# Two-layer hybrid trunk on one core: sum of squares beside the modulation units, products ahead of the modulation, row work inside the projections

## The chip, the core and the metric

The kernel runs on one core of a Trainium2 chip. Five instruction streams work side by side and are held together by semaphores alone: TensorE (matmuls, PE in the profile, with its weight loads as PEld), VectorE (DVE), ScalarE (ACT), GpSimd (POOL) and SyncE (SP, which issues most DMAs). The metric is the device time of one execution in microseconds. A measurement is the median of several executions.

## The reference

Two layers over 384 tokens (128 of a prompt, 256 of a sample) of width 1024. Layer 0 runs an RG-LRU and a gated DeltaNet in parallel, layer 1 a gated linear attention; each layer ends with a mixture of 16 experts. Ahead of each mixer and each mixture stands a normalization whose scale and shift come from a conditioning vector:

```
mod = silu(c) @ ada_w + ada_b            # 6 x 1024: shift, scale, gate for mixer and experts
h   = x * rsqrt(mean(x * x) + 1e-6) * norm_g * (1 + scale) + shift
y, x_br, qkv, z, a_raw, b_raw = split(h @ w_in)
g    = -exp(a_log) * softplus(a_raw + dt_bias)   # decay of the gated delta rule, per head
beta = sigmoid(b_raw)
gc   = cumsum(g)                                 # within chunks, forward and backward
```

The RG-LRU takes `x_br` through a convolution of four taps, two gates per direction and a scan. The gated delta rule takes `q`, `k` and `v` through convolution and silu and uses `gc` and `beta` for its decays. The change concerns the first normalization (that of layer 0's mixer), the six lines above, and where the cumulated decays are computed. What is computed stays the same.

## The kernel before

Activations are kept with features on partitions: `xT`, `hT`, `normed` are 128 x 8 x 384. All data is fp32, so a matmul shows as two instructions. The weights come as units of 1 MB in a ring of six slots: SP waits until a slot is free, requests the next unit, and TensorE waits on the slot's `loaded` semaphore. Each engine's order of work is written out by hand, and every engine executes its own list in order; a wait stops all that stands behind it on that engine.

The opening runs so:

- SP requests the constants, `xT`, eight units of the modulation's weights (`ADA_FIRST`), the tail weights `tw`, and then the units of the projections, each after its slot has been freed.
- VectorE prepares small vectors. ScalarE makes the squares of `xT` in eight instructions into the space of `hT` (line 1367).
- TensorE multiplies each modulation unit when it has landed (`modulate`, line 617, four quarters of the array beside each other). After each pair of units VectorE copies a row block of 512 into `mrow` (line 1894). When all eight units are done, TensorE turns the four row blocks into columns in bank 7 (`turn_rows`, line 623, 32 instructions with two columns each), and then sums the squares over features by matmuls with ones (`mean_square(0)`, line 654, 16 instructions).
- VectorE adds the bias to the turned columns (`modulation`, line 1857) and makes the gains in two instructions. ScalarE makes the root from the sum as Ln and Exp (lines 1369 and 1371).
- In `norm(0)` VectorE multiplies `xT` by the root for eight parts k (line 1885). Each part then gets gain and shift (the affine): parts 0, 3 and 6 on VectorE (line 1881), the others on ScalarE (line 1381). Each affine waits for its own product.
- TensorE multiplies the tail weights (columns `a_raw` and `b_raw`, line 663) as soon as parts of `hT` come. ScalarE evaluates the tail in four instructions and adds 2 to `proj_read`, which permits TensorE the first two projection blocks.
- VectorE turns the tail into decay rows (`gR`, `lbR`, `psR`, `pt`, `gcR`; lines 1901 to 1919), in spaces of their own behind `shared`, then sets up head group 0 (13 small copies, 7 memsets; lines 1924 to 1935), and adds 1 to `group_start`, on which ScalarE waits before it requests the gate weights `lruw` (line 1399) and reads the first block.

Then come the 24 projection blocks of head group 0 (line 813, 16 instructions each, in banks 0 and 1 by turns). Block b + 2 waits until ScalarE has read block b. For blocks 0 to 15 ScalarE copies the bank into a padded row and makes the first tap of the convolution (lines 1464, 1465, 1468), and VectorE adds the three other taps (`conv`, lines 1948 to 1952). After the blocks 1, 4, 7 and 10 TensorE runs the gate matmuls of the RG-LRU (`gates`, line 677), ScalarE evaluates them (`lru_gates`, from line 1411, which waits for the scan before it by `lru_done`), VectorE makes factors one block later (`lru_factors`, lines 1959 to 1962) and scans two blocks later (`lru_scan`, lines 1966 to 1981). From block 6 on TensorE sums the squares of keys (`squares_sum`, line 689) that ScalarE made one block earlier (line 1438); the first of these also waits for `rows_ready`, the end of the row work. A second head group, the output projection, the experts, layer 1 and its experts follow.

Of the kernel before, what the change touches and what calls it, by code (L numbers as in the profile page):

```python
# [12 lines left out]
P = 128  # L13
# [139 lines left out]
def build(nc, ws, vec, const, x_in, rw_in, tail_in, tail2_in, w2_in, lruw_in, s_gdn, s_gla, y_out, st_lru, st_gdn,  # L153
# [7 lines left out]
    with ctx:  # L161
# [130 lines left out]
        tk.at[0] = shared  # L292
# [6 lines left out]
        assert tk.at[0] <= WORK, tk.at  # L299
# [305 lines left out]
        def _(pe):  # L605
# [14 lines left out]
            def turn_rows(out, rows, n):  # L620

                for m in range(n):
                    last = mm(out[:, 2 * m:2 * m + 2], rows[:, m * P:(m + 1) * P], cc("fold"), start=True, stop=True)  # L623
                last.then_inc(mod_turned, 1)

            for i in range(ADA_FIRST):
                n = i % RING
                pe.wait_ge(loaded[n], 16 * (1 + i // RING))
                modulate(n, bank[i // 2][:, (i % 2) * 256:(i % 2) * 256 + 256], range(KD)).then_inc(free[n], 1)
            for n in range(4):  # L630
                pe.wait_ge(mod_rows, n + 1)
                turn_rows(bank[7][:, 8 * n:8 * n + 8], mrow[:, 512 * n:512 * n + 512], 4)
# [26 lines left out]
            mean_square(0)  # L659
# [685 lines left out]
        def _(act):  # L1345
            A = act.activation
            act.wait_ge(const_loaded, 48)
# [8 lines left out]
            def norm(n):  # L1356
# [15 lines left out]
                if n < 4:  # L1372
                    sh = mod[n // 2][:, 24 * (n % 2):24 * (n % 2) + 8, :]
                    for k in NORM_ACT:
                        act.wait_ge(normed_done, 10 * n + k + 3)
                        for q, t0, tn in SEGS:
                            src, dst = normed[:, k, t0:t0 + tn], hT[:, k, t0:t0 + tn]
                            if n == 2 and q:
                                src = src.rearrange("p (r w) -> p w r", w=GRID_W)
                                dst = dst.rearrange("p (w r) -> p w r", w=GRID_W)  # L1380
                            last = A(dst, src, ACT.Identity, scale=gain[:, k, q:q + 1], bias=sh[:, k, q:q + 1])
                        last.then_inc(h_scalar, 1)
# [10 lines left out]
            act.sem_inc(proj_read, 2)  # L1393
# [432 lines left out]
        def _(dve):  # L1826
# [6 lines left out]
            link = line = step_counter(dve, prep)  # L1833
# [26 lines left out]
            def norm(n, permuted=False):  # L1860
# [7 lines left out]
                TS(gain, sc, 1.0, None, ALU.add).then_inc(normed_done, 1)  # L1868
                dve.wait_ge(normed_done, 10 * n + 1)
                TT(gain, gain, bc3(gn, 2), ALU.mult).then_inc(normed_done, 1)  # L1870
                dve.wait_ge(rstd_done, n + 1)

                def affine(k):

                    dve.wait_ge(normed_done, 10 * n + k + 3)
# [8 lines left out]
                for k in range(KD):  # L1884
                    TT(normed[:, k, :], xT[:, k, :], rstd, ALU.mult).then_inc(normed_done, 1)
                    if k - 1 in NORM_DVE:
                        affine(k - 1)
                dve.wait_ge(h_scalar, len(NORM_ACT) * (n + 1))

            dve.sem_inc(mod_read, 1)  # L1890
            for n in range(4):
                i = 2 * n + 1
                dve.wait_ge(free[i % RING], 2 + i // RING)
                V.tensor_copy(mrow[:, n * 512:(n + 1) * 512], bank[n][:]).then_inc(mod_rows, 1)
            dve.wait_ge(mod_turned, 4)
            modulation(0, bank[7], 0, 2 * ADA_FIRST)
            dve.wait_ge(mod_read, 2)
            norm(0)

            dve.wait_ge(tail_act, 5)  # L1900
            link(STT(tv_, tu, 0.0, tabs, ALU.max, ALU.add))
            link(TS(tv_, tv_, arow, -1.0, ALU.mult, ALU.mult))
            for g in range(HG):
                V.tensor_copy(gR[:, g, :], tv_[32 * g:32 * g + 8, :])
                link(V.tensor_copy(lbR[:, g, :], tv_[64 + 32 * g:64 + 32 * g + 8, :]))
            for g in range(HG):
                for c in range(NT):
                    sl = slice(c * P, (c + 1) * P)
                    link(V.tensor_tensor_scan(psR[:, g, sl], ones[0:8], gR[:, g, sl], 0.0, ALU.mult,
                                              ALU.add))  # L1910

            for g in range(HG):
                p3 = psR[:, g, :].rearrange("p (c t) -> p c t", t=P)
                g3 = gR[:, g, :].rearrange("p (c t) -> p c t", t=P)
                t3 = pt[:, g, :].rearrange("p (c t) -> p c t", t=P)
                link(V.tensor_copy(glR[:, g, :], p3[:, :, P - 1]))
                link(TT(t3, g3, bc3(glR[:, g, :], P), ALU.add))
                link(STT(pt[:, g, :], psR[:, g, :], -2.0, pt[:, g, :], ALU.mult, ALU.add))
                link(STT(gcR[:, g, :], pt[:, g, :], cc("bwd", rows=8), psR[:, g, :], ALU.mult, ALU.add))
            dve.sem_inc(rows_ready, 1)  # L1920

            for g in range(HG):
# [14 lines left out]

                link = step_counter(dve, conv_step)
# [154 lines left out]
                for b in range(24):  # L2093
                    if b - 1 in TOKENS_AT:
# [5 lines left out]
                            .then_inc(tr_read, 1)  # L2100
                    if b == SUM_LN[0] + 1:
                        key_rows()
# [513 lines left out]
```

## Time and profile before

| what | us |
|---|---|
| median of 3 runs (lowest, highest) | 1675.28 (1673.46, 1675.73) |
| the profiled execution | 1677.97 |
| its span on the core | 1676.2 |
| PE, PEld busy | 1478.8, 872.6 |
| DVE, ACT, POOL busy | 486.7, 478.9, 149.2 |
| mean granted clock of TensorE | 0.923 of full speed |

The profile is that of one execution. A timeline lists the instructions of an engine in order, merged where they follow each other; in brackets stands the idle time before an instruction and what ended it. The chain of waits follows the work that ended last backwards, at each step to what released it. A granted clock of 1.00 is 2.4 GHz, 0.50 is 1.2 GHz; values between are means over a stretch in which it changed.

### The profile page before, as it was taken

The page shows a single profiled execution, that of the slowest core. Times are in us where ns is not written, and L with a number is a line of the kernel's source. Part 1 is how long each engine was busy: PE and PEld are TensorE (multiplying, and loading weights), DVE is VectorE, ACT ScalarE, POOL GpSimd, SP SyncE. Part 2 cuts the span into 40 slices and gives each one's busy share as a digit, 9 for nine tenths or more (in the row PEclk, how much of TensorE's full clock was granted, in tenths as well). Part 3 has the DMA queues.
Part 4 walks back from the last instruction along what each step waited for, and adds up shares of the span by engine and source line. Part 5 has one row for each costly group of instructions (what it writes and reads, how often), then busy time and mean ns, then how long its engine had stood idle before and what let it go on. Part 6 is the DMA issues. An engine that isn't in the chain of part 4 may idle for free.

```text
span 1676.2 us, 18153 instructions
## 1 busy us (share of the span) xinstructions
PE 1478.8 (88%) x7056; PEld 872.6 (52%) x7056; DVE 486.7 (29%) x1216; ACT 478.9 (29%) x858; POOL 149.2 (9%) x206
## 2 busy tenths in 40 slices
PE   5799999899999989699999984999999599999965
PEld 3456568655557745354333324577775454333325
DVE  1465753256573310410000002643332500000003
ACT  1475423267523210311111112533331311111111
POOL 0000025000014100010000001033330100000000
PEclk7898998899897989899999997889999799999997
DMA  9221137931124740758999966003023659999952
GB/s 374 78 89 51 54 111 254 364 135 50 54 98 178 296 168 0 301 201 332 399 405 406 404 280 231 22 13 131 39 88 107 280 190 365 400 404 410 396 228 98
DMA packets 65465, 355.61 MB, mean 212 GB/s; under 512 B 7968, under 2 KB 8224, under 8 KB 28256
## 3 DMA queue, kind: packets, MB, share of 16 engines
q1 hardware_dynamic: 48032, 317.68, 48.1%
q10 hardware_dynamic: 13888, 24.13, 4.3%
q0 software_dynamic: 3456, 12.58, 2.0%
q8 instruction: 60, 0.98, 0.2%
q14 instruction: 29, 0.24, 0.0%
HBM read 332.86 MB, written 27.27 MB: 215 GB/s over the span
## 4 chain that ended last, share of the span: by engine, by line
PE 70%; DMA 11%; DVE 6%; ACT 6%; issue 3%; SPq 2%; ACTq 0%; POOL 0%; DVEq 0%; POOLq 0%
PE bank L813 13%; PE bank L1042 9%; DMA ring<-ws 6%; PE bank L1060 5%; PE bank L976 5%; PE bank L1093 5%; PE bank L1254 4%; DMA work<-ws 4%; PE bank L1105 3%; PE bank L617 2%; PE bank L1330 2%; PE bank L1265 2%; PE bank L1030 2%; PE bank L623 1%; PE bank L1275 1%
## 5 line engine op out<-in xcount | busy, mean ns | idle before, releaser
L813 PE MATMUL bank<-hT,ring 128*128 128x384 f32 x768 | 269.1, 508 | 3.9 <-ACTq L1393 3.9
L813 PEld LDWEIGHTS bank<-hT,ring 128*128 128x128 f32 x768 | 149.7, 199 | 104.6 <-issue 17.3
L1042 PE MATMUL bank<-ring,work 128*128 128x512 f32 x192 | 87.6, 608 | 10.7 <-DMA ring<-ws 10.5
L2343 DVE TENSOR_TENSOR work<-bank,work 128x512 f32<-128x512 f32 x12 | 8.3, 694 | 301.3 <-PE bank L1042 301.3
L976 PE MATMUL bank<-mix,ring 128*128 128x384 f32 x256 | 85.6, 499 | 6.8 <-DVE mix L2212 6.8
L1042 PE MATMUL bank<-work 128*128 128x512 f32 x192 | 85.5, 596 | 6.3 <-DMA work<-ws 6.1
L1254 PE MATMUL bank<-hT,ring 128*128 128x384 f32 x256 | 86.9, 500 | 2.0 <-ACT work L1687 1.4
L1060 PE MATMUL bank<-work 128*64 128x512 f32 x320 | 77.8, 597 | 5.9 <-DMA work<-ws 5.9
L617 PE MATMUL bank<-ring,small 128*32 128x256 f32 x768 | 55.2, 438 | 29.4 <-DMA ring<-ws 25.2
L2345 DVE TENSOR_TENSOR work<-bank,work 64x512 f32<-64x512 f32 x20 | 13.7, 684 | 226.4 <-PE bank L1073 131.6
L1060 PE MATMUL bank<-ring,work 128*64 128x512 f32 x320 | 73.7, 596 | 0.0
L976 PEld LDWEIGHTS bank<-mix,ring 128*128 128x128 f32 x256 | 49.9, 196 | 42.0 <-DVE mix L2212 6.9
L1615 ACT ACTIVATE work<-bank 64x512 f32<-64x512 f32 x20 | 11.9, 596 | 206.3 <-PE bank L1060 206.3
L1254 PEld LDWEIGHTS bank<-hT,ring 128*128 128x128 f32 x256 | 49.8, 196 | 37.7 <-issue 2.7
L1042 PEld LDWEIGHTS bank<-ring,work 128*128 128x128 f32 x192 | 36.0, 193 | 60.8 <-issue 47.1
L1042 PEld LDWEIGHTS bank<-work 128*128 128x128 f32 x192 | 35.8, 190 | 55.0 <-issue 47.2
L1798 POOL DMA_INDIRECT mix<-y_slots,flag x12 | 12.0, 999 | 581.6 <-DMA y_slots<-work 578.6
L1948 DVE SCALAR_TENSOR_TENSOR work<-work,small 128x387 f32<-128x387 f32 x64 | 39.8, 622 | 77.9 <-ACT work L1468 75.9
L1060 PEld LDWEIGHTS bank<-work 128*64 128x64 f32 x320 | 23.8, 136 | 58.7 <-issue 45.4
L617 PEld LDWEIGHTS bank<-ring,small 128*32 128x32 f32 x768 | 25.0, 122 | 53.6 <-issue 25.0
L1060 PEld LDWEIGHTS bank<-ring,work 128*64 128x64 f32 x320 | 24.6, 137 | 47.9 <-issue 44.3
L1367 ACT ACTIVATE hT<-xT 128x384 f32<-128x384 f32 x24 | 11.8, 518 | 123.7 <-DVE xT L2221 86.5
(390 smaller groups left out, 2327.3 us busy)
## 6 DMA issues: line engine op xcount, KB each, us to landing
ring<-ws SPq DMA_DIRECT2D x192, 1024.0 KB, 9.8
work<-ws SPq DMA_DIRECT2D x96, 1024.0 KB, 14.4
y_slots<-work ACTq DMA_DIRECT2D x24, 256.0 KB, 7.3
x_slots<-s_gla SPq DMA_DIRECT2D x22, 256.0 KB, 5.0
work<-x_slots ACTq DMA_DIRECT2D x40, 128.0 KB, 6.8
y_slots<-work ACTq DMA_DIRECT2D x40, 128.0 KB, 7.6
work<-x_slots ACTq DMA_DIRECT2D x16, 256.0 KB, 8.2
xT<-x_in SPq DMA_DIRECT2D x2, 1536.0 KB, 9.4
```

The costliest lines, as they stand in the source:

```text
L617: last = mm(out[j:j + 32], cs[:, k, :], w[:, :, k, :], start=(k < 4), stop=(k >= 4))
L813: last = mm(bank[b % 2][:, 0:T], w[:, b % 2, k, :], hT[:, k, :], start=(k == 0), stop=(k == KD - 1))
L976: last = mm(bank[m % 2][:, 0:T], w[:, k, :], mix[:, k, :], start=(k == 0), stop=(k == 2 * KD - 1))
L1030: last = mm(bk[half][:, m * CAP:(m + 1) * CAP], htok[:, t, f * P:(f + 1) * P], sel[e][:, t, :], start=(t == 0), stop=(t == NT - 1))
L1042: last = mm(bank[2 + kind][:], xg[p % 2][:, k, :], w[:, k % 4, :], start=(k == 0), stop=(k == KD - 1))
L1060: last = mm(out, x[:, k % 4, k // 4, :], w[:, k % 4, :], start=(k == 0), stop=(k == KD - 1))
L1093: last = mm(bank[5 + half][:], hidT1[:, j * P:(j + 1) * P], w[:, j % 2, half * 512:(half + 1) * 512], start=(j == 0), stop=(j == 3))
L1105: last = mm(bank[5][half * NARROW:(half + 1) * NARROW], hidT1[:, j * NARROW:(j + 1) * NARROW], w[:, j % 2, half * 512:(half + 1) * 512], s ...
L1254: last = mm(bank[2 * i + m][:, 0:T], w[:, m, k, :], hT[:, k, :], start=(k == 0), stop=(k == KD - 1))
L1265: last = mm(bank[4 + t // 2][:, t % 2 * 256:t % 2 * 256 + 256], hT[:, k, t * P:(t + 1) * P], w[:, k, :], start=(k == 0), stop=(k == KD - 1))
L1330: last = mm(bank[m % 2][:, 0:T], w[:, m % 2, k, :], mix[:, k, :], start=(k == 0), stop=(k == KD - 1))
L1948: link(STT(a, x[:, n:n + 387], w[:, n:n + 1], a, ALU.mult, ALU.add), g * CONV)
```

## The change

- TensorE runs one eighth of the sum of squares right behind each modulation unit, and turns the row blocks 0, 1 and 2 behind the units 3, 5 and 7; block 3 comes after the last unit.
- VectorE sets up head group 0 (`group_setup(0)`) ahead of `norm(0)`. In `norm(0)` it makes all eight products first, then waits for the turned columns, adds the bias, makes the gains, and does its three affines. ScalarE's five affines wait for the gains too, instead of for one product each.
- ScalarE adds 2 to `proj_read` at the very beginning of its list.
- The row work is cut into `row_sums` (the evaluated tail to the scans) and `row_turns` (from the row ends to `gcR`). VectorE runs the first ahead of block 2's convolution and the second ahead of block 3's. `prep_link` is the old step counter under a name that survives.
- The tail weights and the row work's temporaries move to the space of `kTok`, `vTok` and `oT`, so that they don't lie over the padded rows.

```diff
-        tk.at[0] = shared
+        tk.at[0] = 2 * H * T
         tw = tk(KD * P, KD, P)
...
+            def first_turn(n):
+                pe.wait_ge(mod_rows, n + 1)
+                turn_rows(bank[7][:, 8 * n:8 * n + 8], mrow[:, 512 * n:512 * n + 512], 4)
+
             for i in range(ADA_FIRST):
                 n = i % RING
                 pe.wait_ge(loaded[n], 16 * (1 + i // RING))
                 modulate(n, bank[i // 2][:, (i % 2) * 256:(i % 2) * 256 + 256], range(KD)).then_inc(free[n], 1)
-            for n in range(4):
-                pe.wait_ge(mod_rows, n + 1)
-                turn_rows(bank[7][:, 8 * n:8 * n + 8], mrow[:, 512 * n:512 * n + 512], 4)
+                pe.wait_ge(sq_done, i + 1)
+                last = mm(bank[6][:, 0:T], ones, squares[:, i, :], start=(i == 0), stop=(i == KD - 1))
+                if i == KD - 1:
+                    last.then_inc(ms_done, 1)
+                if i in (3, 5, 7):
+                    first_turn(i // 2 - 1)
+            first_turn(3)
...
-            mean_square(0)
             pe.wait_ge(tail_loaded, 16)
...
         def _(act):
             A = act.activation
+            act.sem_inc(proj_read, 2)
...
-                        act.wait_ge(normed_done, 10 * n + k + 3)
+                        act.wait_ge(normed_done, 10 * n + (k + 3 if n else 10))
...
             link(A(tabs, tabs, ACT.Ln, bias=1.0))
-            act.sem_inc(proj_read, 2)
...
+                def gains():
+                    at = 10 * n if n else KD
+                    TS(gain, sc, 1.0, None, ALU.add).then_inc(normed_done, 1)
+                    dve.wait_ge(normed_done, at + 1)
+                    TT(gain, gain, bc3(gn, 2), ALU.mult).then_inc(normed_done, 1)
+
+                if n:
+                    gains()
                 dve.wait_ge(rstd_done, n + 1)
...
                 for k in range(KD):
                     TT(normed[:, k, :], xT[:, k, :], rstd, ALU.mult).then_inc(normed_done, 1)
-                    if k - 1 in NORM_DVE:
+                    if n and k - 1 in NORM_DVE:
                         affine(k - 1)
+                if n == 0:
+                    dve.wait_ge(mod_turned, 4)
+                    modulation(0, bank[7], 0, 2 * ADA_FIRST)
+                    dve.wait_ge(mod_read, 2)
+                    gains()
+                    for k in NORM_DVE:
+                        affine(k)
                 dve.wait_ge(h_scalar, len(NORM_ACT) * (n + 1))
...
+            def row_sums():
+                dve.wait_ge(tail_act, 5)
+                prep_link(STT(tv_, tu, 0.0, tabs, ALU.max, ALU.add))
...
+            def row_turns():
+                for g in range(HG):
+                    p3 = psR[:, g, :].rearrange("p (c t) -> p c t", t=P)
...
+                dve.sem_inc(rows_ready, 1)
...
+            group_setup(0)
+            norm(0)
+
+            for g in range(HG):
+                if g:
+                    group_setup(g)
                 link = step_counter(dve, conv_step)
...
+                    if g == 0 and b == 2:
+                        row_sums()
+                    if g == 0 and b == 3:
+                        row_turns()
                     if b == SUM_LN[0] + 1:
                         key_rows()
                     if b < 16:
```

The bodies of `row_sums`, `row_turns` and `group_setup` hold the instructions that stood between `norm(0)` and the loop over blocks, unchanged.

## Rows read from the trace of the kernel before

**Rows 1.** Chain of waits, 0 to 200 us: start us, us, what
```profile
16.49 13.29 DMA ring<-ws
...
31.76 6.92 PE bank L623 x32
38.68 7.56 PE bank L654 x16
46.26 0.58 ACT small L1369
...
48.71 1.03 DVE mix L1885 x2
...
50.47 6.86 PE bank L663 x16
...
61.14 0.57 DVE work L1901
...
72.31 0.44 ACTq L1399
...
76.33 2.85 PE bank L677 x8
79.18 15.48 PE bank L813 x48
```

**Rows 2.** Timeline, TensorE: start us, us, engine, line, operation, out<-in, [idle before <-releaser]
```profile
17.41 1.07 PE L617 MATMUL bank<-ring,small 128*32 128x256 f32 x16 [0.99 <-DMA ring<-ws]
...
24.87 1.93 PE L617 MATMUL bank<-ring,small 128*32 128x256 f32 x16 [0.79 <-DMA ring<-ws]
...
61.22 13.45 PE L813 MATMUL bank<-hT,ring 128*128 128x384 f32 x32 [3.90 <-ACTq L1393]
```

**Rows 3.** Stretches: us; busy PE, PEld, DVE, ACT, POOL; clock, DMA share, GB/s
```profile
24.00:26.00 2.00, 1.21 (x16) 0.59 (x16) 0.00 (x0) 0.00 (x0) 0.00 (x0) 0.50 1.03 430
46.00:48.00 2.00, 0.23 (x1) 0.00 (x0) 0.00 (x0) 1.72 (x2) 0.00 (x0) 1.00 0.02 8
50.00:52.00 2.00, 1.53 (x3) 0.96 (x4) 2.00 (x6) 1.94 (x5) 0.00 (x0) 0.50 0.00 0
52.00:54.00 2.00, 2.00 (x6) 1.13 (x5) 2.00 (x6) 1.94 (x5) 0.00 (x0) 0.65 0.00 0
```

**Rows 4.** Groups of VectorE, 12 to 60 us: count | busy, mean ns | idle
```profile
L1885 DVE TENSOR_TENSOR mix<-xT,small 128x384 f32<-128x384 f32 x8 | 4.0, 552 | 9.4 <-ACT small L1371 9.4
L1894 DVE COPY work<-bank 128x512 f32<-128x512 f32 x4 | 2.8, 692 | 17.0 <-PE bank L617 17.0
```

**Rows 5.** Timeline, VectorE and ScalarE, opening
```profile
38.72 0.19 DVE L1857 TENSOR_TENSOR small<-bank,vecs 128x32 f32<-128x32 f32 x1 [6.20 <-PE bank L623]
...
49.78 4.96 ACT L1381 ACTIVATE hT<-mix,small 128x128 f32<-128x128 f32 x10 [1.10 <-DVE mix L1885]
...
66.36 0.16 DVE L1916 COPY work<-work 8x3 f32<-8x3 f32 x1
...
70.47 0.39 DVE L1924 COPY small<-small 128x8 f32<-128x8 f32 x4
...
71.57 0.27 DVE L1935 MEMSET work<- 128x256 f32 x1
```

**Rows 6.** Timeline, first projection blocks
```profile
85.78 1.28 DVE L1948 SCALAR_TENSOR_TENSOR work<-work,small 128x387 f32<-128x387 f32 x2 [7.40 <-ACT work L1468]
...
89.63 0.95 DVE L1962 SCALAR_TENSOR_TENSOR work<-work 128x768 f32<-128x768 f32 x1
...
90.87 1.28 DVE L1948 SCALAR_TENSOR_TENSOR work<-work,small 128x387 f32<-128x387 f32 x2 [0.29 <-ACT work L1468]
...
96.98 1.28 ACT L1411 ACT_TABLE_LOAD   x1 [0.99 <-DVEq L1981]
...
105.84 0.52 ACT L1438 ACTIVATE work<-work 128x384 f32<-128x384 f32 x1
...
107.49 0.81 PE L689 MATMUL bank<-work,cst 128*8 128x384 f32 x2
```

More of the change, by code:

```diff
@@ L298, in build @@
         arow = tk(1)
-        assert tk.at[0] <= WORK, tk.at
+        assert tk.at[0] <= 5 * H * T, tk.at
         tk = carve(work, RING * SLOT)
@@ L1830, in _ @@
             dve.wait_ge(const_loaded, 48)
-            link = line = step_counter(dve, prep)
+            link = line = prep_link = step_counter(dve, prep)
             dve.wait_ge(prep_exp, 5)
@@ L1867, in norm @@
                     dve.wait_ge(h_scalar, len(NORM_ACT) * n)
-                TS(gain, sc, 1.0, None, ALU.add).then_inc(normed_done, 1)
-                dve.wait_ge(normed_done, 10 * n + 1)
-                TT(gain, gain, bc3(gn, 2), ALU.mult).then_inc(normed_done, 1)
+                def gains():
[5 more added lines that the diff above has]
+                    gains()
                 dve.wait_ge(rstd_done, n + 1)
                 def affine(k):
-                    dve.wait_ge(normed_done, 10 * n + k + 3)
+                    dve.wait_ge(normed_done, 10 * n + (k + 3 if n else 10))
                     for q, t0, tn in SEGS:
@@ L1885, in norm @@
                     TT(normed[:, k, :], xT[:, k, :], rstd, ALU.mult).then_inc(normed_done, 1)
-                    if k - 1 in NORM_DVE:
+                    if n and k - 1 in NORM_DVE:
                         affine(k - 1)
-                dve.wait_ge(h_scalar, len(NORM_ACT) * (n + 1))
[L1890 to L1919, printed above, removed]
@@ L1920, in _ @@
-            dve.sem_inc(rows_ready, 1)
-            for g in range(HG):
+                if n == 0:
[5 more added lines that the diff above has]
+                        affine(k)
+                dve.wait_ge(h_scalar, len(NORM_ACT) * (n + 1))
+            def row_sums():
+                dve.wait_ge(tail_act, 5)
+                prep_link(STT(tv_, tu, 0.0, tabs, ALU.max, ALU.add))
+                prep_link(TS(tv_, tv_, arow, -1.0, ALU.mult, ALU.mult))
+                for g in range(HG):
+                    V.tensor_copy(gR[:, g, :], tv_[32 * g:32 * g + 8, :])
+                    prep_link(V.tensor_copy(lbR[:, g, :], tv_[64 + 32 * g:64 + 32 * g + 8, :]))
+                for g in range(HG):
+                    for c in range(NT):
+                        sl = slice(c * P, (c + 1) * P)
+                        prep_link(V.tensor_tensor_scan(psR[:, g, sl], ones[0:8], gR[:, g, sl], 0.0, ALU.mult,
+                                                  ALU.add))
@@ new lines, in row_turns @@
+            def row_turns():
+                for g in range(HG):
+                    p3 = psR[:, g, :].rearrange("p (c t) -> p c t", t=P)
+                    g3 = gR[:, g, :].rearrange("p (c t) -> p c t", t=P)
+                    t3 = pt[:, g, :].rearrange("p (c t) -> p c t", t=P)
+                    prep_link(V.tensor_copy(glR[:, g, :], p3[:, :, P - 1]))
+                    prep_link(TT(t3, g3, bc3(glR[:, g, :], P), ALU.add))
+                    prep_link(STT(pt[:, g, :], psR[:, g, :], -2.0, pt[:, g, :], ALU.mult, ALU.add))
+                    prep_link(STT(gcR[:, g, :], pt[:, g, :], cc("bwd", rows=8), psR[:, g, :], ALU.mult, ALU.add))
+                dve.sem_inc(rows_ready, 1)
@@ L1923, in _, with group_setup @@
+            def group_setup(g):
                 for n, src in enumerate((nsp4, psp4, hba, hbx)):
@@ L1936, in _ @@
                 dve.wait_ge(group_start, g + 1)
+            dve.sem_inc(mod_read, 1)
+            for n in range(4):
+                i = 2 * n + 1
+                dve.wait_ge(free[i % RING], 2 + i // RING)
+                V.tensor_copy(mrow[:, n * 512:(n + 1) * 512], bank[n][:]).then_inc(mod_rows, 1)
+            group_setup(0)
+            norm(0)
+            for g in range(HG):
+                if g:
+                    group_setup(g)
                 link = step_counter(dve, conv_step)
```

## The prediction

> **What bounds the kernel now.** I read the chain of waits first, over the first 200 us, because the change touches only what lies before the projections of head group 0 and the first blocks of them. The reader is to see one string of pieces on different engines with almost no overlap [rows 1]: the weight stream of the eight modulation units ends at 29.78; the last unit; the 32 turning matmuls (6.92 us); the sum of squares (7.56); the root on ScalarE; products and affines; the tail matmuls (6.86), which end at 57.33; ScalarE's work on the tail and VectorE's row work, which keep the gate weights waiting until 72.31; and only at 76.33 the first gate matmuls. From there TensorE is the chain.
>
> Second came TensorE's timeline [rows 2] with the granted clock by stretch [rows 3]. Three modulation units land in 24.87 - 17.41 us, one each 2.49, and a unit costs 1.07 us where it ran fast and 1.93 where the granted clock was 0.50 (24 to 26), so TensorE waits for the stream. After 46 the DMA engines stand at a share of 0.02: the first weights of the projections are in long before they are used. The first two projection blocks take 13.45 us because they begin, after 3.9 us of idleness, at the low clock; later blocks take 15.48/3 = 5.16 us [rows 1].
>
> Third came the timeline of VectorE and ScalarE, for the prices of the moved pieces [rows 4, 5] and for the gaps into which they go [rows 6].
>
> **The change part by part.** Times are those of the profiled execution of before.
>
> *Sum of squares behind the units.* One eighth is two matmul instructions of 15.48/48 = 0.32 us at the full clock, 0.65 together (about 1.3 at 1.2 GHz, twice that). The squares are made of x, which SP requests ahead of the units, so nothing waits for them. A turn of one row block is a quarter of 6.92, 1.73 us. Two of the four turns also go between the units. From the unit that lands at 17.41 + 2.49 = 19.9 on, TensorE then has no gap: five units and eighths of 1.07 + 0.65 and two turns come to 12.06 us, so the sum is ready at 31.95 in place of 46.24. That takes the full clock. Bounds: at best the last unit is not late (29.8 + 1.72 = 31.5); at worst all is at the low clock from the first unit on (17.41 - 2 x 2.49 = 12.4), 8 x (1.93 + 1.3) + 3.46 = 29.3 us, and the sum is ready at 41.7. I take 31.95, the end to which the unit at 17.41 is nearest: TensorE now has 1.72 us or more of work in each 2.49, where it had 1.07 when the clock fell.
>
> The Trainium skill, page "TensorE: Matmul & The Clock Gate", section "HAM oscillation — how this bites in real kernels", speaks against this: where matmuls alternate with waits for transfers, each tile comes back at the low clock, and work should be kept contiguous. By that rule the interleaved eighths would be paid double, which is the first rival below. The trace bears it out in part: the unit at 24.87 did so (1.93), the one at 17.41, also behind a transfer, did not (1.07).
>
> *Root, products, gains.* Root: 46.26 to 48.71 [rows 1], 2.45 us, unchanged, to 34.4. All eight products now run at once on VectorE, 4.0 us [rows 4], to 38.4. The other two turns (3.46) run on TensorE from 31.95 to 35.4, hidden behind root and products; so is the copy of the last row (0.69 [rows 4]). The group setup, moved ahead of the root, is 71.57 + 0.27 - 70.47 = 1.4 us [rows 5] and runs from about 32.0 to 33.4, while VectorE waits for the root; without that cover it costs 1.4. Modulation and the two gains are three small instructions from 0.19 us on, about 0.65 with their waits, to 39.05. So the modulation, which stood ahead of everything, is now behind the products and nearly free, and what is late next is the products.
>
> *Affines and tail.* All wait for the gains now. The first affine gave TensorE its start 50.47 - 48.71 - 1.03 = 0.73 us after it began: 39.8. ScalarE's ten take 4.96 us [rows 5], to 44.0, ahead of TensorE's need at the old pace. The tail follows an idle stretch of 4.4 us, as before (4.2), so I take its 6.86 us, to 46.65; bounds 5.2 (16 x 0.32) and 10.4 (all low).
>
> *Projections no longer wait for the tail's evaluation.* ScalarE gives the two bank permits at the beginning. Blocks 0 and 1 follow the tail without a gap, and TensorE runs at the full clock by then, so 10.3 us and not 13.45: to 56.95. ScalarE's tail work (57.33 to 61.14, 3.8 us) and its two DMA issues (0.44 each) stand ahead of its first read; they end at about 51.3, and block 0 ends at 51.8, so they are hidden by half a microsecond. The weights issued by 51.2 have 5.7 us to land; before, they had 3.6 at most (72.75 to 76.33). SP's first issue for the projections waits for the seventh unit, about 0.3 us later than before; the first block needs it 17 us later. The first gates start at 56.95 against 76.33: **19.4 us gained**.
>
> *Row work inside the projections.* Sums: 61.14 to 66.36, 5.2 us; turns: 66.36 to 70.47, 4.1 us at most [rows 1, 5]. The sums stand between block 1's and block 2's convolutions, where VectorE is idle for 7.40 us [rows 6]; about 1.6 of that goes, since the gates no longer stand still from block 1's end (74.67) to 76.33, while that block's reads and first tap still take their time. 5.8 us cover 5.2. The turns have no cover: VectorE is free for only 0.29 us ahead of block 3's convolution (90.87). Behind it on VectorE is the first scan; ScalarE's gate work waits for it (96.98, idle 0.99 for VectorE's queue); behind that stands the square at 105.84, and for that TensorE's L689. So 3.8 us later on VectorE, 3.8 on ScalarE: the square ends at 110.2 in place of 106.4, and TensorE, which would come at 107.5, stands still for **2.7 us**. Bounds: 0, if the slack is larger than the rows show, and 4.1. ScalarE has its slack back by the next gates, where it waits for TensorE's blocks. What the stall does to the clock: the 3.90 us gap cost 13.45 - 10.3 = 3.1 us, the 1.66 us gap ahead of 76.33 nothing (16 x 0.32 us a block behind it); 2.7 lies nearer to the second, so 0, with 3.1 as the other end.
>
> Sum: 19.4 - 2.7 = 16.7. Behind it all is handed on, as far as the chain shows: nothing there is tied to a fixed time, since weights are requested when slots come free. The profiled execution took 1677.97 (span 1676.2), 2.7 more than the median of 1675.28. So 1661.3 against the profiled one, and **1658.6** as a median.
>
> **The rivals.** (1) *TensorE falls to the low clock between the units*, at the same place as before. From 23.3 (fourth unit, its eighth and the first turn done) four units and eighths at 3.23 and a turn of 1.73 end at 38.0, 6.0 us later: gain 10.7, 1664.6; all low, 1668.3. For it: 0.50 at 24 to 26 although units then filled 1.93 of 2.49 us. Against: 1.07 us a unit at 17.41, with less work than now.
>
> (2) *The turns find slack.* If ScalarE's order lets the square through in time, there is no stall: gain 19.4, 1655.9; with the tail at the full clock as well, 1654.2. For it: most of the wait is built on one row's idle 0.99. Against: engines are in order, and nothing separates that row from the square.
>
> (3) *The gain isn't handed on.* A later wait on a transfer or on ScalarE gives back the 16.7: 1675. For it: much of the kernel streams weights. Against: the DMA share of 0.02 behind 46, and requests that hang on TensorE.
>
> (4) *Slower: the projections stay at the low clock.* Place: blocks 0 to 7, with the stall inside them. Each block at 1.2 GHz costs 5.16 more; from 3.2 blocks on (16.7/5.16) the change loses, and eight low blocks give +41 - 17, about 1699. For it: every gap near 4 us here was followed by 0.50 (50 to 52). Against: the clock was rising again at 52 to 54, some 3 us into the tail, and two blocks of 13.45 hold about 3 us of loss, not 10.
>
> **How the numbers follow.** Forecast 0.62 (alone 1656.5 to 1662); rival 1 0.18; rival 2 0.11; rival 3 0.04; rival 4 0.05. The range 1654 to 1667 holds the forecast, rival 2 and most of rival 1, and takes in the bounds of stall and tail. 0.2% (3.4 us) is what a measurement of this kernel can tell from no change: faster 0.91, same 0.04, slower 0.05.
>
> **What would show it.** Right: matmuls of the sum between the units, sum ready near 32; TensorE idle from about 35.4 to 39.8; no gap between tail and first projection; first gates near 57; VectorE without idle time ahead of block 3's convolution; a TensorE gap of 2 to 3 us ahead of the first L689 counterpart, at about 88. Wrong: units of 1.9 us behind 22 and the sum at 36 or more (rival 1); no such gap (rival 2); a granted clock of 0.50 over whole projection blocks (rival 4); gates at 57 with an unchanged end (rival 3).

## The result and the profile after

| | before | changed |
|---|---|---|
| median of 6 runs each, us | 1674.78 | 1658.71 |
| lowest to highest | 1668.1 to 1676.72 | 1651.48 to 1662.28 |
| the profiled execution (span) | 1677.97 (1676.2) | 1657.16 (1655.4) |
| DVE, ACT busy, us | 486.7, 478.9 | 486.4, 478.7 |

The ratio is 0.9906 (95% interval 0.9888 to 0.9923): 15.7 us shorter, between 12.9 and 18.8. The forecast was 1658.6. No work was taken away, as the busy times show; the whole gain is order.

The chain of waits of the changed kernel over its first 200 us (start us, us, what) is to be read beside [rows 1]. Line numbers have moved: 636 is the sum, 671 the tail, 821 the projections, 685 the gates.

```profile
18.44 12.43 DMA ring<-ws
30.91 1.07 PE bank L617 x16
...
32.86 0.58 ACT small L1378
35.38 3.84 DVE mix L1899 x8
39.78 0.68 DVE hT L1895 x2
...
48.12 10.32 PE bank L821 x32
```

The sum of squares ends at 32.85, 1.95 us after the last unit begins, where 16.4 us lay between the two [rows 1]. The turning matmuls are gone from the chain, and so are modulation and tail evaluation; the tail is followed by the blocks without a step between them.

TensorE's timeline of the changed kernel answers to [rows 2]:

```profile
25.94 1.07 PE L617 MATMUL bank<-ring,small 128*32 128x256 f32 x16 [0.42 <-DMA ring<-ws]
...
27.69 0.95 PE L623 MATMUL bank<-cst,work 128*128 128x2 f32 x8
...
32.66 1.84 PE L623 MATMUL bank<-cst,work 128*128 128x2 f32 x16
40.59 7.53 PE L671 MATMUL bank<-hT,work 128*128 128x384 f32 x16 [6.09 <-DVE hT L1895]
...
58.28 2.74 PE L685 MATMUL bank<-work 128*128 128x384 f32 x8
...
91.86 0.81 PE L697 MATMUL bank<-work,cst 128*8 128x384 f32 x2 [2.46 <-ACT work L1446]
...
93.26 6.74 PE L821 MATMUL bank<-hT,ring 128*128 128x384 f32 x16
99.84 2.74 PE L685 MATMUL bank<-work 128*128 128x384 f32 x8
```

The first unit takes 1.93 us and the second 1.31; from the third on units keep 1.07 us to the end. A turn between them is 0.95. The first gap, from the end of the last turn (34.5) to the tail, is 6.09 us. The second gap, 2.46 us behind block 6, was not there before the change, and block 7, which follows it, took 6.74 us instead of 5.33.

Stretches of the changed kernel, columns as in [rows 3] (the clock is the third value from the end):

```profile
28.00:32.00 4.00, 3.58 (x41) 1.78 (x40) 0.00 (x0) 0.00 (x0) 0.00 (x0) 1.00 0.84 307
36.00:40.00 4.00, 0.00 (x0) 0.00 (x0) 3.90 (x11) 0.22 (x1) 0.00 (x0) 0.76 1.02 424
40.00:44.00 4.00, 3.41 (x6) 1.92 (x7) 1.60 (x6) 4.00 (x10) 0.00 (x0) 0.50 1.00 422
92.00:96.00 4.00, 4.00 (x10) 2.18 (x9) 3.93 (x7) 3.91 (x6) 0.00 (x0) 0.59 0.01 4
```

The clock is full between the units, where [rows 3] had 0.50 at 24 to 26; it falls in the gap ahead of the tail, as before, and once more behind the second gap. Ahead of 22 us the profile's granted clock is no guide: it reads 1.00 there before and after the change, whether a unit took 1.93 us or 1.07, so in that stretch a unit's own time has to be read.

VectorE and ScalarE in the first blocks, beside [rows 6]:

```profile
67.63 1.28 DVE L1977 SCALAR_TENSOR_TENSOR work<-work,small 128x387 f32<-128x387 f32 x2 [0.47 <-ACT work L1476]
...
72.35 0.15 DVE L1932 COPY work<-work 8x3 f32<-8x3 f32 x1
...
76.44 1.28 DVE L1977 SCALAR_TENSOR_TENSOR work<-work,small 128x387 f32<-128x387 f32 x2 [0.16 <-DVE work L1935]
...
82.42 1.28 ACT L1419 ACT_TABLE_LOAD   x1 [4.59 <-DVEq L2010]
...
91.29 0.52 ACT L1446 ACTIVATE work<-work 128x384 f32<-128x384 f32 x1
```

Block 2's convolution begins after 0.47 us of idleness (7.40 before): the row sums fill the gap. The row turns (72.35 to 76.28) stand ahead of block 3's convolution, which begins right behind them. ScalarE's gate work now waits 4.59 us for VectorE's scan (0.99 before), and its square ends at 91.8, when TensorE goes on.

Executions differ by a microsecond in when the weight stream begins (the last unit begins at 29.83 before and 30.91 after). So all that follows counts from the begin of the last unit. Its begin and the gates behind block 7 in the kernel before:

```profile
29.83 1.93 PE L617 MATMUL bank<-ring,small 128*32 128x256 f32 x16 [0.55 <-DMA ring<-ws]
...
113.78 2.74 PE L677 MATMUL bank<-work 128*128 128x384 f32 x8
```

| kernel | first gates | gates behind block 7 | rest of the span |
|---|---|---|---|
| before | 46.5 | 84.0 | 1562.4 |
| changed | 27.4 | 68.9 | 1555.6 |

The opening to the gates behind block 7 is 15.0 us shorter, and just as much when counted from the begin of the first unit (12.53 before and 13.62 after). The rest was 6.8 us shorter in this pair of executions, and the stream began 1.1 us later, which explains why the two profiled times differ by 20.8 and the medians by 16; the experiments show below that the rest scatters like this whatever the opening does.

### The profile page after: what moved, and what is told of

It is laid out like the page before. It is cut to its first block, busy times and chain, and to the rows that moved or that the text cites. A ratio compares the mean times of both kernels' runs of the same rounds, so it can differ in the third digit from the quotient of the medians.

```text
span 1655.4 us, 18155 instructions
## 1 busy us (share of the span) xinstructions
PE 1463.4 (88%) x7056; PEld 859.3 (52%) x7056; DVE 486.4 (29%) x1216; ACT 478.7 (29%) x858; POOL 149.1 (9%) x206
## 4 chain that ended last, share of the span: by engine, by line
PE 69%; DMA 12%; DVE 7%; ACT 6%; issue 3%; SPq 2%; ACTq 0%; POOL 0%; DVEq 0%; POOLq 0%
PE bank L821 13%; PE bank L1050 9%; DMA ring<-ws 7%; PE bank L1068 5%; PE bank L1101 5%; PE bank L984 5%; PE bank L1262 4%; DMA work<-ws 4%; PE bank L1113 3%; PE bank L617 2%; PE bank L1338 2%; PE bank L1273 2%; PE bank L1038 2%; PE bank L1283 1%; PE bank L655 1%
```

## The experiments

The kernels a1 to a5 are the changed kernel with one edit, a6 to a8 join several, and the last, b1, is the kernel before with one edit. Medians are of 4 to 12 runs; ratios are to the kernel before on the same chip. The intervals of a1 to a5 all overlap that of the changed kernel (0.9888 to 0.9923), so what these five show is read from one trace each. In the twelve traces the last unit begins 17.3 to 18.8 us after the first, so differences between kernels of up to 1.5 us can hang on where the count begins.

**Row turns two blocks later (a1).**

```diff
-                    if g == 0 and b == 3:
+                    if g == 0 and b == 5:
                         row_turns()
```

> The changed kernel with one edit: the row turns (8 instructions, about 4 us on VectorE) stand ahead of block 5's convolution instead of block 3's. Theory: the turns held up block 3's convolution, the first scan, ScalarE's gate work and the first square, which cost TensorE a gap of 2.5 us ahead of the first squares_sum and then 1.4 us at the low clock in block 6. VectorE is idle for 5.0 us ahead of block 5's convolution, so the turns are covered there: no TensorE gap ahead of the first squares_sum, a granted clock of 1.00 through block 6, the gates behind block 7 start 65 us after the last modulation unit begins (69.1 in the changed kernel), the whole 3.9 us shorter, about 1655. Rival (VectorE's row work is simply too much for these blocks, wherever it stands): the gap turns up again a block or two later, and the time stays at about 1658.7.

Measured: 1655.52, ratio 0.9897 (0.9874 to 0.992). The total alone can't separate it from the changed kernel (0.9888 to 0.9923); the trace does. TensorE, then VectorE (start us, us, engine, line, operation):

```profile
88.34 0.81 PE L697 MATMUL bank<-work,cst 128*8 128x384 f32 x2
...
89.46 5.33 PE L821 MATMUL bank<-hT,ring 128*128 128x384 f32 x16
94.62 2.74 PE L685 MATMUL bank<-work 128*128 128x384 f32 x8
```

```profile
79.93 0.16 DVE L1932 COPY work<-work 8x3 f32<-8x3 f32 x1
...
84.86 1.28 DVE L1977 SCALAR_TENSOR_TENSOR work<-work,small 128x387 f32<-128x387 f32 x2 [0.97 <-ACT work L1476]
```

The turns run from 79.93 to 83.9, VectorE is still idle for 0.97 us behind them, and TensorE has no gap ahead of the first sum of keys. Block 7 takes 5.33 us (the expectation calls the block behind the gap block 6). The gates behind block 7 begin 64.1 us after the last unit begins, against 68.9; 0.6 of the difference lies in the tail, 4.2 in gap and clock. The rival, a gap a block later, did not come.

**Modulation ahead of the root again (a2).**

```diff
-                        act.wait_ge(normed_done, 10 * n + (k + 3 if n else 10))
+                        act.wait_ge(normed_done, 10 * n + k + 3)
...
-                if n:
-                    gains()
+                gains()
                 dve.wait_ge(rstd_done, n + 1)
...
-                    if n and k - 1 in NORM_DVE:
+                    if k - 1 in NORM_DVE:
                         affine(k - 1)
-                if n == 0:
-                    dve.wait_ge(mod_turned, 4)
-                    modulation(0, bank[7], 0, 2 * ADA_FIRST)
-                    dve.wait_ge(mod_read, 2)
-                    gains()
-                    for k in NORM_DVE:
-                        affine(k)
...
             group_setup(0)
+            dve.wait_ge(mod_turned, 4)
+            modulation(0, bank[7], 0, 2 * ADA_FIRST)
+            dve.wait_ge(mod_read, 2)
             norm(0)
```

> The changed kernel with the products put back behind the modulation: VectorE waits for the turned columns, adds the bias and makes the gains ahead of its wait for the root, and each affine again waits for its own product only. Theory (the moved products are a loss once the turns lie beside the units): in the changed kernel the turned columns are there 3.6 us after the last unit begins and the root 4.4 us, so modulation and gains (0.65) fit ahead of the root, and the tail can begin 1.8 us behind the root in place of 5.3; the first gates come 3.5 to 4.2 us earlier (23.3 to 24.0 us after the last unit begins, against 27.5), the whole about 1655. Rival (the products ahead of the modulation carry part of the gain, as the change means them to): the wait for the turned columns now holds up the products, the tail begins no earlier or up to 1 us later, 1658.7 to 1660.

Measured: 1655.57, ratio 0.9883 (0.9858 to 0.9909). TensorE:

```profile
31.26 1.07 PE L617 MATMUL bank<-ring,small 128*32 128x256 f32 x16 [0.80 <-DMA ring<-ws]
...
37.41 7.02 PE L671 MATMUL bank<-hT,work 128*128 128x384 f32 x16 [2.56 <-DVE hT L1894]
...
54.59 2.74 PE L685 MATMUL bank<-work 128*128 128x384 f32 x8
```

The tail begins 6.15 us after the last unit begins (9.68 in the changed kernel), the first gates 23.3 (27.4), those behind block 7 at 64.8 (68.9). The turns end 3.6 us after the last unit begins and the root 4.4. So the products ahead of the modulation are no gain in this kernel: with the turns beside the units the columns are there before the root, and the order of the change makes TensorE wait for all eight products instead of two.

**The sum of squares in one piece behind the last unit (a3).**

```diff
-                pe.wait_ge(sq_done, i + 1)
-                last = mm(bank[6][:, 0:T], ones, squares[:, i, :], start=(i == 0), stop=(i == KD - 1))
                 if i == KD - 1:
+                    for k in range(KD):
+                        pe.wait_ge(sq_done, k + 1)
+                        last = mm(bank[6][:, 0:T], ones, squares[:, k, :], start=(k == 0), stop=(k == KD - 1))
                     last.then_inc(ms_done, 1)
```

> The changed kernel with the eight eighths of the sum of squares put back into one piece behind the last unit (the turns stay beside the units). Theory: the sum's matmuls are hidden between the units only because these wait for transfers, and they also keep the clock up there. Undone, the units fall to 1.9 us each and a granted clock of 0.50 before the last one, the sum takes about 7.5 us behind it, ready 9.4 us after the last unit begins in place of 1.95; the first gates 7.5 us later (35.0 in place of 27.5), the whole about 1666. Rival (only the matmuls' own time at the full clock was hidden, the clock is not touched by them): units of 1.07, sum 5.2 us, ready at 6.3, the whole 1663.

Measured: 1663.52, ratio 0.9936 (0.9912 to 0.9959). TensorE, then two stretches:

```profile
25.53 1.94 PE L617 MATMUL bank<-ring,small 128*32 128x256 f32 x16 [1.28 <-DMA ring<-ws]
...
29.19 3.36 PE L617 MATMUL bank<-ring,small 128*32 128x256 f32 x32
32.48 5.43 PE L638 MATMUL bank<-hT,cst 128*128 128x384 f32 x16
...
62.98 2.74 PE L686 MATMUL bank<-work 128*128 128x384 f32 x8
```

```profile
28.00:32.00 4.00, 4.00 (x34) 2.52 (x38) 0.22 (x1) 0.00 (x0) 0.00 (x0) 0.50 0.44 177
32.00:36.00 4.00, 4.00 (x19) 2.20 (x12) 1.97 (x21) 0.00 (x0) 0.00 (x0) 0.98 0.91 311
```

Half of each theory holds. The first four units take 1.71 to 1.94 us, the fifth 1.07, and the sixth, behind a wait, 1.94 again; the granted clock is 0.50 from 28 to 32. So it is with the eighths between them that the units come to 1.07 us and stay there. But the sum itself ran at the full clock, 5.43 us: the last turn and the two last units follow each other without a gap, and the clock was back by 32. Its end is 7.0 us behind the begin of the last unit (about 30.9) in place of 1.95, the first gates 32.1 in place of 27.4: the interleaving is worth 4.7 to 5 us; the medians differ by 4.8. Nearly all of that is the sum's own time, which is hidden between the units; the slower units themselves cost little, since the last one begins 17.7 us after the first here and 17.3 in the changed kernel.

**The permit behind the tail's evaluation (a4).**

```diff
             A = act.activation
-            act.sem_inc(proj_read, 2)
...
             link(A(tabs, tabs, ACT.Ln, bias=1.0))
+            act.sem_inc(proj_read, 2)
```

> The changed kernel with ScalarE's permit for the first two projection blocks put back behind its evaluation of the tail. Theory: TensorE then stands still for 3.9 us between tail and block 0 as it did before, and begins block 0 at the low clock, which costs another 3.1 us; of the 6.9 us a part is not lost where ScalarE and VectorE had been late anyway (block 0's reads): the first gates 6 to 7 us later (33.5 to 34.5 us after the last unit begins, against 27.5), the whole about 1665. Rival (the wait alone counts, the clock comes back at once): 3.9 us, 1662.6.

Measured: 1661.87, ratio 0.9929 (0.9908 to 0.9951). TensorE:

```profile
51.60 12.21 PE L821 MATMUL bank<-hT,ring 128*128 128x384 f32 x32 [3.90 <-ACTq L1401]
63.65 2.74 PE L685 MATMUL bank<-work 128*128 128x384 f32 x8
...
98.36 5.33 PE L821 MATMUL bank<-hT,ring 128*128 128x384 f32 x16
```

The gap of 3.90 us is that of [rows 2] to the hundredth; the two blocks take 12.21 instead of 10.48. The first gates come at 33.4, 6.0 us later, as expected (0.2 of it in the tail, which took 7.75). Behind block 7 only 4.3 are left: the gap of 2.46 us ahead of block 7 was there here too, but this time the clock did not fall behind it (5.33).

**All row work ahead of the blocks (a5).**

```diff
             norm(0)
+            row_sums()
+            row_turns()
...
-                    if g == 0 and b == 2:
-                        row_sums()
-                    if g == 0 and b == 3:
-                        row_turns()
```

> The changed kernel with the row sums and row turns put back ahead of all projection blocks on VectorE (behind norm(0)). Theory: the 9.3 us of row work then begin when the tail is evaluated, 21 us after the last unit begins, and hold up block 0's convolution until about 30.3 (23.8 in the changed kernel); the first gates wait for it and start at about 32.4 instead of 27.4, 5.0 us later. In return VectorE has nothing in the way at block 3, so the 2.46 us gap and the low clock behind it are gone: the gates behind block 7 start at 69 to 70 (68.9), the whole 1658 to 1660. Rival (inside the projections the row work costs nothing but the 2.5 us gap, so ahead of them it costs its full 9.3): gates behind block 7 at 75, the whole 1665.

Measured: 1662.46, ratio 0.9925 (0.9899 to 0.9951). TensorE:

```profile
64.12 4.23 PE L685 MATMUL bank<-work 128*128 128x384 f32 x8 [4.95 <-DVE work L1983]
...
96.66 0.81 PE L697 MATMUL bank<-work,cst 128*8 128x384 f32 x2
```

The gates wait 4.95 us for block 0's convolution, as worked out, and the later gap is gone. What the expectation left out is the clock: the gates behind the 4.95 us took 4.23 instead of 2.74, and the tail of this execution 8.36. So the gates behind block 7 come at 72.1, 3.2 later than in the changed kernel and 2 to 3 later than expected, though far from the rival's 75.

**Both gains together (a6).** The edits of a1 and a2.

> The changed kernel with both gains found so far: modulation and gains ahead of the root, affines each behind their own product, and the row turns ahead of block 5's convolution. Theory (the two lie at different places of one chain and add): first gates 23.3 us after the last unit begins, no gap ahead of the first squares_sum, gates behind block 7 at 60.5 to 61 (68.9 in the changed kernel), the whole 8 us shorter, 1650 to 1651. Rival (a chain that begins earlier meets another wait, such as the gate weights or block 2's first tap, now that the row sums end later than it): only one of the two is gained, 1654 to 1655.

Measured: 1648.92, ratio 0.9857 (0.9828 to 0.9885). TensorE:

```profile
37.44 8.09 PE L671 MATMUL bank<-hT,work 128*128 128x384 f32 x16 [2.56 <-DVE hT L1894]
...
86.74 0.81 PE L697 MATMUL bank<-work,cst 128*8 128x384 f32 x2
...
93.03 2.74 PE L685 MATMUL bank<-work 128*128 128x384 f32 x8
```

The gains add. The gates behind block 7 come at 61.8 (68.9 in the changed kernel), a microsecond behind the expectation, which is the tail: it began at the low clock and took 8.09 us. Its interval lies just below that of the changed kernel.

**The sum two eighths at a time behind the first four units (a7).**

```diff
+                for k in range(2 * i, 2 * i + 2) if i < 4 else ():
+                    pe.wait_ge(sq_done, k + 1)
+                    last = mm(bank[6][:, 0:T], ones, squares[:, k, :], start=(k == 0), stop=(k == KD - 1))
...
-                if i in (3, 5, 7):
-                    first_turn(i // 2 - 1)
+                if i in (4, 5, 6):
+                    first_turn(i - 4)
```

with the copy of the last row block behind the products on VectorE, and the row turns ahead of block 5.

> The changed kernel with the row turns ahead of block 5, and with the sum of squares two eighths behind each of the first four units instead of one behind each of eight; the turns stand behind the units 4, 5 and 6; VectorE makes the products before it copies the last row block. Theory: the sum is ready before unit 5, root and products are done when the last unit ends, and only the copy (0.69), the last turn (0.95 to 1.73), modulation and gains (0.65) and the first affine (0.75) lie between it and the tail: the tail begins 4.2 to 5.9 us after the last unit begins (9.7 in the changed kernel, 6.15 with the modulation first), the first gates 21.5 to 23, the whole about 1649 to 1651. Rival (without eighths between the last units the clock falls there as it did in the kernel before): units and turns at the low clock, tail at 6 or later and itself slow, no better than with the modulation first.

Measured: 1650.84, ratio 0.9866 (0.9841 to 0.989); it can't be told from a6. TensorE, then VectorE:

```profile
30.97 1.07 PE L617 MATMUL bank<-ring,small 128*32 128x256 f32 x16
34.65 1.29 PE L623 MATMUL bank<-cst,work 128*128 128x2 f32 x8 [2.61 <-DVE work L1963]
37.44 7.72 PE L672 MATMUL bank<-hT,work 128*128 128x384 f32 x16 [1.50 <-DVE hT L1896]
```

```profile
28.14 0.69 DVE L1963 COPY work<-bank 128x512 f32<-128x512 f32 x1 [3.78 <-PE bank L617]
...
30.15 3.84 DVE L1900 TENSOR_TENSOR mix<-xT,small 128x384 f32<-128x384 f32 x8
```

Neither account of it was right. The clock did not fall (units of 1.07). But the products, whose root was there at about 27.6, stood on VectorE behind the third copy and the group setup, and the third copy waited for a unit that the eighths had delayed; they ran from 30.15 to 33.9, the last copy had to wait for them, and TensorE with it (2.61 us). The tail begins 6.5 us after the last unit begins.

**The same with VectorE's order mended (a8), beside both gains once more (a6_again).** Group setup first, the products behind the second copy, the third and fourth copies behind the products, the third turn behind the last unit. The edit is shown against a7.

```diff
-                if i in (4, 5, 6):
+                if i in (4, 5):
                     first_turn(i - 4)
+            first_turn(2)
             first_turn(3)
...
+            group_setup(0)
-            for n in range(3):
+            for n in range(2):
                 take_first(n)
-            group_setup(0)
...
                 if n == 0:
+                    take_first(2)
                     take_first(3)
```

> The kernel of a7 with VectorE's order changed: group setup first of all, products right behind the copy of the second row block, copies of the third and fourth row blocks behind the products; the third turn moves behind the last unit. Theory (a7 lost its gain because the products stood behind the third copy and the group setup, which waited for delayed units, and not because the idea is wrong): the products run from about 27.6 to 31.4, the last unit begins about 1 us earlier than in a7 relative to the stream, copies and turns follow each other, the tail begins 4.5 to 5 us after the last unit begins (6.5 in a7, 6.15 with the modulation first), the first gates 22 to 23.5, the whole 1.5 us under that of both gains together: about 1647 to 1649. Rival (the two copies and turns behind the last unit cost what the early products save): tail at 6 or later, no better than both gains together.

> The kernel of a6 once more, beside a8 on the same chip, to tell the two apart. Theory: tail 6.15 us after the last unit begins, first gates 23.3 to 24.4, gates behind block 7 at 60.7 to 61.8, the whole 1.5 us above a8. Rival (a8 is no better): equal or shorter.

Measured: a8 1648.84, ratio 0.985 (0.983 to 0.9871); a6 again 1650.96, ratio 0.9859 (0.9841 to 0.9878). TensorE, then VectorE, of a8:

```profile
31.21 1.07 PE L617 MATMUL bank<-ring,small 128*32 128x256 f32 x16 [0.42 <-DMA ring<-ws]
...
36.26 6.96 PE L673 MATMUL bank<-hT,work 128*128 128x384 f32 x16 [1.50 <-DVE hT L1897]
...
53.37 2.74 PE L687 MATMUL bank<-work 128*128 128x384 f32 x8
...
90.71 2.74 PE L687 MATMUL bank<-work 128*128 128x384 f32 x8
```

```profile
28.31 3.84 DVE L1901 TENSOR_TENSOR mix<-xT,small 128x384 f32<-128x384 f32 x8 [3.22 <-ACT small L1382]
```

The products now begin with the root (28.31) and are done before the copies, the tail begins 5.05 us after the last unit begins, the first gates 22.2 (23.4 in a6 again), those behind block 7 59.5 (60.7). So the cause named for a7 was the right one. Whether a8 is ahead of a6 isn't shown: counted from the last unit it is by 1.2 us, but in a8 that unit began 18.2 us after the first and in a6 again 17.3, and counted from the first unit the gates behind block 7 are only 0.3 us apart (77.7 and 78.0). The totals don't separate the two; both intervals lie below that of the changed kernel.

**The permit alone in the kernel before (b1).** The edit of a4 the other way round.

> The kernel before the change with one part of it alone: ScalarE's permit for the first two projection blocks at the beginning. Theory (the parts are tied to each other): TensorE begins block 0 right behind the tail and has both blocks done near 68 instead of 74.7, but ScalarE still reads block 0 only when VectorE's row work and group setup have ended (72.8), so the first gates start at 76.3 as before, 46.5 us after the last unit begins, and the time is that of the kernel before, within 1 us. Rival (the permit is worth what it cost to take it back in the changed kernel, 6 us at the first gates): gates at 70, the whole 3 to 6 us shorter.

Measured: 1675.46, ratio 1.0016 (0.9999 to 1.0032): nothing gained. TensorE, then ScalarE's first read of block 0:

```profile
57.38 10.48 PE L813 MATMUL bank<-hT,ring 128*128 128x384 f32 x32
76.62 4.98 PE L677 MATMUL bank<-work 128*128 128x384 f32 x8 [8.76 <-DVE work L1952]
```

```profile
73.09 0.28 ACT L1464 ACTIVATE work<-bank 128x128 f32<-128x128 f32 x1 [11.82 <-DVE work L1935]
```

The two blocks were done at 67.9, and then TensorE stood still for 8.76 us, since ScalarE waited 11.82 us for the group setup behind the row work. The first gates come at 46.6 (46.5 before). What the expectation left out is the clock behind that gap: these gates took 4.98 us (2.85 before), and those behind block 7 come at 86.2, 2.2 us later than before. The permit, worth 6 us in the changed kernel, is worth nothing without the moved row work, and in this trace costs 2 us.

The rest of the span, from the gates behind block 7 to the end, was 1552.5, 1555.1, 1555.5, 1555.4, 1557.8, 1559.0, 1555.2, 1545.9, 1552.8 and 1557.0 us in these ten executions (a1 to a8, a6 again, b1). It does not follow the length of the opening, and b1, which is the kernel before from there on, has 1557.0: the 1562.4 of the profiled execution before is scatter.

## Why the prediction was right

Times are again from the begin of the last unit, the forecast's own converted by its 29.83.

| step | forecast | measured |
|---|---|---|
| sum ready | 2.1 | 1.95 |
| root | 2.45 us | 2.5 |
| eight products | 4.0 us | 3.84 |
| modulation and gains | 0.65 us | 0.65 |
| tail begins | 10.0 | 9.7 |
| tail | 6.86 us | 7.53 |
| blocks 0 and 1 | 10.3 us | 10.32 |
| first gates | 27.1 | 27.4 |
| gap ahead of the first sum of keys | 2.7 us | 2.46 |
| low clock behind it | 0 (up to 3.1) | 1.4 |
| gain at the gates behind block 7 | 16.7 | 15.0 |

- *Sum behind the units*: right, and for the reason given; from the third unit on they took 1.07 us, and a3 shows that the eighths did it. In all nine traces with the sum between the units these take 1.07 us from the third on; in the three without, units of 1.9 us come back as late as the sixth (a3) or the eighth (before, b1). The rule of the Trainium skill weighed there (page "TensorE: Matmul & The Clock Gate", section "HAM oscillation — how this bites in real kernels"), that tiles between waits for transfers come back at the low clock, is told there of waits longer than a tile's own work. The unit of a3 behind a wait of 1.28 us, with 1.07 for the unit before it, came back so (1.94); the changed kernel's two units behind waits of 0.42 us did not (1.07), so they are no case of that rule. Rival 1 fell. A turn between the units was sized at 1.73 us from rows at the low clock; at the full clock it is 0.95, so TensorE had 0.42 us to spare ahead of the last unit. A unit with its eighth was sized at 1.72 us and took 1.84 from start to start; that the sum still came out 0.2 us early is the two errors cancelling.
- *Root, products, gains*: sizes right. What I did not draw from them is that the products are on the chain only because the change puts all of them ahead of the gains. I named them as what is late next and left it at that; a2 shows that this costs 3.5 us at the tail's begin. So one part of the change is a loss here, and the gain is that of the others.
- *Tail*: it took 7.53 us in place of 6.86. The idle stretch ahead of it was 6.09 us and not 4.4, because the turns were done earlier; but the tail took 6.89 to 8.36 us behind the same stretch in a1, a3, a4 and a5, so the length of the stretch doesn't settle its price.
- *Permit and hidden tail evaluation*: right (a4: 6.0 us; ScalarE was ready 0.6 us before block 0 ended). That it hangs on the moved row work, b1 shows.
- *Row work*: the sums are covered, with 0.47 us left of the 0.6 forecast. The turns cost the gap that was named, by the way that was named (convolution, scan, ScalarE's gates, square): a1 takes it away, and rival 2 fell. The price of the clock behind the gap is the term that was mis-sized to the forecast's cost, 1.4 us in block 7 and 0.3 in the three small matmuls ahead of it: I took 0 because 2.7 us lay nearer to a gap of 1.66 without a fall. In three of the four executions with this gap (changed, a2, a3) block 7 took 6.27 to 6.74 us, in one (a4) 5.33.
- *Handed on*: right. Rivals 3 and 4 fell: the rest of the span does not give the gain back, and of the first eight blocks only the one behind the gap lost time to the clock.

No run takes back the turns between the units or the early group setup by itself; that these are off the chain is read from the trace alone.

The sum came out at 15.0 to the gates behind block 7, and at 15.7 (12.9 to 18.8) over all, against 16.7. The closeness of 1658.71 to 1658.6 is partly luck: the intervals are some 3 us to each side.

## What to carry to other kernels

Follow the chain engine by engine and price each moved piece by the idle time that it finds at its new place: the same 4 us of row work cost about 4 us ahead of one convolution and nothing two blocks later. When two inputs of a step change their order of arrival, look again at which of them the step should wait for last; a reordering that helped the old timing can stand in the way of the new one. And parts of a change may be worth nothing alone and 6 us together, so take them out one at a time from the changed kernel as well as putting them one at a time into the old one.

## What the runs showed of the hardware

- The same gap of 2.46 us on TensorE was followed by the low clock in three executions and not in a fourth; the tail, behind idle stretches of 1.5 to 6.1 us, always began at the low clock and took 6.84 to 8.36 us for the same 16 instructions. Such stretches have no fixed price.
- A turn (128 x 128 weights, two columns) took 0.216 us an instruction at the low clock (6.92/32) and 0.115 at the full one (1.84/16), though next to nothing streams through the array. The 32 weight loads took 6.90 of the 6.99 us at the low clock and the 16 at the full one 2.08, so the weight load goes with the granted clock too.
